# VectorE adds one v row in four to the residual itself in the first three expert rounds

**Profiler page.** One profiled execution on the slowest core, in us unless ns is written; L12 is line 12 of the kernel. 1 busy time (PEld: TensorE's weight loads), 2 busy tenths in 40 slices (PEclk: granted clock), 3 DMA queues, 4 the chain that ended last, 5 costly groups with the idle time before them and its releaser, 6 DMA issues.

```text
span 2415.6 us, 24203 instructions
## 1 busy us (share of the span) xinstructions
PE 2108.1 (87%) x7260; PEld 1239.9 (51%) x7260; DVE 1419.9 (59%) x3004; ACT 878.4 (36%) x2125; POOL 996.0 (41%) x1076
## 2 busy tenths in 40 slices
PE   7889999889999986699797989897899989877766
PEld 5667887668868643255343444343345434333322
DVE  3475455464467438976476746466755549684444
ACT  3454444554534413373233234222334323222221
POOL 0000000000000006677557647656755756777773
PEclk9999999899999889899899999999999999899999
DMA  8415546135535349899999999999999999999997
GB/s 299 170 64 180 181 153 222 70 114 193 189 140 191 141 156 413 346 401 406 412 414 409 414 414 409 413 415 410 410 417 376 404 412 403 410 409 410 409 410 291
DMA packets 172681, 754.69 MB, mean 312 GB/s; under 512 B 19184, under 2 KB 19344, under 8 KB 152736
## 3 DMA queue, kind: packets, MB, share of 16 engines
q0 software_dynamic: 148640, 544.05, 56.8%
q1 hardware_dynamic: 21584, 197.14, 22.0%
q10 hardware_dynamic: 2352, 12.24, 1.3%
HBM read 752.28 MB, written 4.22 MB: 313 GB/s over the span
## 4 chain that ended last, share of the span: by engine, by line
PE 54%; DMA 20%; DVE 10%; POOL 8%; issue 4%; ACT 2%; DVEq 1%; ACTq 0%; POOLq 0%; SPq 0%
PE ps L925 15%; DMA Z<-v,experts 15%; POOL Z L2290 8%; PE ps L670 7%; PE ps L945 7%; PE ps L672 7%; PE ps L671 7%; DMA Z<-u,experts 4%; DVE Z L1945 3%; PE ps L1000 1%; DMA ring<-panels 1%; PE ps L1065 1%; DVE ring_lo L1767 1%; PE ps L660 1%; PE ps L991 1%
## 5 line engine op out<-in xcount | busy, mean ns | idle before, releaser
L925 PE MATMUL ps<-Z 128*128 128x512 f32 x2048 | 971.1, 630 | 211.7 <-DMA Z<-v,experts 183.1
L1945 DVE CUSTOM_DVE_ANT_0 Z<-Z,ps 128x1024 f32<-128x1024 f32 x512 | 609.6, 1219 | 322.2 <-DMA Z<-u,experts 309.4
L925 PEld LDWEIGHTS ps<-Z 128*128 128x128 f32 x2048 | 403.0, 202 | 741.8 <-issue 473.3
L2290 POOL DMA_INDIRECT Z<-u,experts x512 | 482.8, 943 | 335.8 <-issue 136.1
L2290 POOL DMA_INDIRECT Z<-v,experts x512 | 489.3, 956 | 298.8 <-PE ps L925 190.0
L1767 DVE TENSOR_TENSOR ring_lo<-ring,ring_hi 128x1024 fp32r<-128x1024 f32 x212 | 247.6, 1220 | 192.8 <-ACT ring_hi L1231 192.4
L670 PE MATMUL ps<-ring_hi,xT_lo 128*128 128x512 f32 x592 | 236.9, 400 | 13.3 <-DVE xT_lo L1815 8.0
L945 PE MATMUL ps<-ring,o 128*128 128x512 f32 x560 | 247.8, 596 | 0.7 <-ACT o L1408 0.7
L671 PE MATMUL ps<-ring_lo,xT 128*128 128x512 f32 x592 | 232.5, 393 | 0.0
L672 PE MATMUL ps<-ring_hi,xT 128*128 128x512 f32 x592 | 232.2, 392 | 0.0
L1389 ACT ACTIVATE hdot<-hdot 128x4 f32<-128x4 f32 x128 | 26.4, 206 | 543.0 <-DVE hdot L1945 542.9
(11 more groups left out here) (271 smaller groups left out, 1951.4 us busy)
## 6 DMA issues: line engine op xcount, KB each, us to landing
ring<-panels SPq DMA_DIRECT2D x106, 1024.0 KB, 5.0
ring<-panels SPq DMA_DIRECT2D x40, 2048.0 KB, 10.4
Z<-u,experts POOLq DMA_INDIRECT x512, 14.4
Z<-v,experts POOLq DMA_INDIRECT x512, 15.0
gain<-gains ACTq DMA_DIRECT2D x4, 1024.0 KB, 4.8
pj<-keys ACTq DMA_DIRECT2D x4, 1024.0 KB, 8.2
bias_lines<-bias_line POOLq DMA_DIRECT2D x1, 3072.0 KB, 16.4
gain<-gains ACTq DMA_DIRECT2D x5, 512.0 KB, 6.8
```

Source lines behind the costliest of these rows:

```text
L925: last = mm(ps[:, c, :], diag[s], vrow[s][:, c * NC:(c + 1) * NC], start=slot == 0, stop=slot == SLOTS - 1)
L1945: v.tensor_tensor_reduce(out=row, in0=row, in1=dotted, scale=1.0, scalar=0.0, op0=ALU.mult, op1=ALU.add, accum_out=hdot[:, t, slot:slot + 1])\
L2290: g.indirect_dma_start(out=rows[s], out_offset=None, in_=tables[layer], in_offset=bass.IndirectOffsetOnAxis(ap=experts[:, t, slot:slot + 1 ...
```

**Timings so far.**

| | before |
|---|---|
| time, median of 3 | 2419.2 us |
| time of the profiled execution | 2417.9 us |
| its span | 2415.6 us |
| TensorE matmul busy | 2108.1 us (87%) |
| VectorE busy | 1419.9 us (59%) |
| ScalarE busy | 878.4 us (36%) |
| GpSimd busy | 996.0 us (41%) |
| moved by DMA | 754.69 MB, of it 544.05 MB in GpSimd's gathers |
| mean granted clock of TensorE | 0.951 |

**Task.**

```python
h = h + peer_ffn(rms_norm(h, ffn_norms[i]), *peer_args[i])
...
def one_chunk(args):            # 128 tokens: x, experts (128 each), gate
    xc, ec, gc = args
    h = jax.nn.gelu(jnp.einsum('ted,td->te', u[ec], xc))
    return jnp.einsum('te,ted->td', gc.astype(h.dtype) * h, v[ec])
```

**Modification.** In windows 0 to 2 the first slot of each tick (96 slots of 512) is left out of TensorE's sum and gets no diagonal matrix. VectorE multiplies its v row with the weight and adds it to `h` in place, in one instruction over 128x1024 after the dot products of the next tick. Waits and counts are split into those of VectorE's rows and those of TensorE's. Window 3 is as before.

```diff
+SUMMED = [n % SLICE == 0 and n < (len(WINDOWS) - 1) * SLOTS for n in range(len(WINDOWS) * SLOTS)]
+BY_PE = list(itertools.accumulate(not summed for summed in SUMMED))
+BY_DVE = list(itertools.accumulate(SUMMED))
...
+        def v_done(eng, n):
+
+            eng.wait_ge(v_summed if SUMMED[n] else v_used, (BY_DVE if SUMMED[n] else BY_PE)[n])
...
                 for n in range(tick * SLICE, (tick + 1) * SLICE):
                     slot, s = n % SLOTS, n % RING
-                    if slot == 0 and n > 0:
+                    if SUMMED[n]:
+                        continue
+                    first = BY_PE[n] == 1 + (BY_PE[n - slot - 1] if n > slot else 0)
+                    if first and n >= SLOTS:
                         pe.wait_ge(folded, n // SLOTS)
                     pe.wait_ge(v_landed[s], 16 * (n // RING + 1))
-                    pe.wait_ge(diag_ready, n + 1)
+                    pe.wait_ge(diag_ready, BY_PE[n])
                     for c in range(2):
                         last = mm(ps[:, c, :], diag[s], vrow[s][:, c * NC:(c + 1) * NC],
-                                  start=slot == 0, stop=slot == SLOTS - 1)
+                                  start=first, stop=slot == SLOTS - 1)
                     last.then_inc(v_used, 1)
...
                 for s in range(SLICE):
-                    f(own[:, s:s + 1], cols[:, s:s + 1], ACT.Copy, scale=gate_w[:, t, slot + s:slot + s + 1])
+                    n = tick * SLICE + s
+                    if n >= 2 * SLICE and SUMMED[n - 2 * SLICE]:
+                        act.wait_ge(v_summed, BY_DVE[n - 2 * SLICE])
+                    last = f(own[:, s:s + 1], cols[:, s:s + 1], ACT.Copy, scale=gate_w[:, t, slot + s:slot + s + 1])
+                    if SUMMED[n]:
+                        last.then_inc(weight_ready, 1)
                 act.drain()
                 for s in range(SLICE):
                     n = tick * SLICE + s
-                    if n >= RING:
-                        act.wait_ge(v_used, n - RING + 1)
+                    if SUMMED[n]:
+                        continue
+                    if n >= RING and not SUMMED[n - RING]:
+                        v_done(act, n - RING)
                     f(diag[n % RING], ident, ACT.Copy, scale=own[:, s:s + 1]).then_inc(diag_ready, 1)
...
+            def sum_row(tick):
+
+                n, t = tick * SLICE, tick // TICKS % TILES
+                dve.wait_ge(v_landed[n % RING], 16 * (n // RING + 1))
+                dve.wait_ge(weight_ready, BY_DVE[n])
+                w = n % (2 * SLICE)
+                dve.drain()
+                v.scalar_tensor_tensor(out=h[:, t, :], in0=vrow[n % RING], scalar=wslot[:, w:w + 1], in1=h[:, t, :],
+                                       op0=ALU.mult, op1=ALU.add).then_inc(v_summed, 1)
+
             def fold(window):
 
                 t = window % TILES
-                dve.wait_ge(v_used, SLOTS * (window + 1))
+                dve.wait_ge(v_used, BY_PE[SLOTS * (window + 1) - 1])
+                dve.drain()
...
             for tick in range(len(WINDOWS) * TICKS):
                 expert_dots(tick)
+                if tick > 0 and SUMMED[(tick - 1) * SLICE]:
+                    sum_row(tick - 1)
                 steps.upto(tick)
...
-                    if n >= RING:
-                        pool.wait_ge(u_used if rows is urow else v_used, n - RING + 1)
+                    if n >= RING and rows is urow:
+                        pool.wait_ge(u_used, n - RING + 1)
+                    elif n >= RING:
+                        v_done(pool, n - RING)
```

More of the change, by code:

```diff
@@ L11 @@
 from contextlib import ExitStack
+import itertools
 import math
@@ L515, in build @@
         v_used = sem("v_used")
+        v_summed = sem("v_summed")
+        weight_ready = sem("weight_ready")
         routed = sem("routed")
```

**Predicted.** The prediction took the DMA gathers, near 409 GB/s, to bound the expert windows. A 6 us gain where TensorE is shared, less 1 us at 2020 us, made 5 us: 2414 us, 8 times in 10 between 2403 and 2430.

**Outcome.** The kernel needs nearly the same time, 0.49% more.

The changed kernel takes 2429.33 us (median of 8 runs, 2426.87 to 2432.64) against 2417.74 us (8 runs, 2415.31 to 2421.64) for the kernel before on the same chip. The ratio is 1.0049, 95% interval 1.0038 to 1.0060: about 11.6 us slower. The profiled executions have spans of 2430.4 and 2415.6 us.

A forecast was written before the change was run, and what follows sets the result against it.

The forecast's parts named there:

- The gathers bound the expert windows, so most of what TensorE saves is worth nothing.: Expert windows: DMA engines at share 1.0, near 409 GB/s even where TensorE has no gap; most of its saving worth nothing.
- VectorE's work grows from 4.9 to 6.1 us in a tick that the DMA makes 10.3 us long.: Per tick: VectorE's work rises from 4.9 to 6.1 us, within about 10.3 us of DMA (4.2 MB at 409 GB/s).
- The stretch at 2020 us may cost 1 us.: At 2020 us, VectorE 87% busy: some four more passes make 39.8 of 40 us, which may cost 1 us.
- TensorE's relief wins 6 us where attention scores share it.: Stretches 1840 to 1880 and 1070 to 1100 us lose 7.5 us together against 409 GB/s; relief wins back 6 us.
- 192 matmuls of 630 ns, 121 us, go from TensorE, 5.0 to 3.8 us a tick.: TensorE, v rows: loses 192 matmuls of 630 ns, 121 us; its share per tick falls from 5.0 to 3.8 us.
- A pass costs 1.22 us.: VectorE: 96 passes over 128x1024 at 1.22 us each, priced by the dot product over the same shape, 117 us.
- If the wait for a v row holds back the dot products, 2433 us.: VectorE works in order: a wait delays dot products and u buffers; gathers held 0.15 us per pass give 2433 us.

**Why the prediction was wrong.**

The prediction was 2414 us, 5 us faster; the kernel became 11.6 us slower, and 2429.3 us lies just inside its range of 2403 to 2430 us, on the other side of the kernel before.

The main cause of the measured 11.6 us is VectorE's own list at the start of the expert windows. There it also ranks six heads of the first tile of tokens and chooses their experts; a tick with a ranked head lasted 11.02 us before, VectorE working without a gap, and 12.35 us after. In the profiled executions the first nine ticks took 104.75 us before and 115.82 us after, 11.1 us more, and the other 118 ticks 1.6 us more. With the sums of the first eight ticks' rows left out (a row of one tick is summed in the next) the kernel took 2417.64 us, level with the kernel before; with the sums of these eight rows alone it took 2426.64 us, 9.4 us more. The other 88 sums come out level, their gains paid back by losses of the same size: without the first eight, the 118 ticks behind the first nine took 1363.5 us against 1363.3 us. Held gather issues (told of below) are not the cause at the start, as GpSimd waited there for VectorE's dot products anyway (25.4 us from 930 to 1040 us, 17.9 before).

Point by point:

- "The gathers bound the expert windows, so most of what TensorE saves is worth nothing." Right for most of the time: the rate stayed at 405 to 413 GB/s in most stretches on both sides. But it was said of all the windows, and it is false in their first 100 us, where VectorE set the tick.
- "VectorE's work grows from 4.9 to 6.1 us in a tick that the DMA makes 10.3 us long." This step failed. It prices the passes at next to nothing. It compares an average of the dot products and the new pass with the tick, and leaves out what else stands in VectorE's list. Where that is a ranked head of about 6.4 us, the list was 11.0 us long, over the 10.3 already, and every pass counts in full. The stretch from 960 to 1000 us (VectorE busy 37.2 of 40 us before) was not in the sum; it and the next one lost 9.8 us by the rates. Behind the first nine ticks, too, the passes were priced at 1 us, and cost 8.5 us where TensorE was not relieved.
- "The stretch at 2020 us may cost 1 us." The place was right and the size was not: from 2000 to 2100 us the rate fell from 406 to 377 GB/s, 7.1 us by the rates, though not all of it became time, as the 118 ticks behind the first nine took only 1.6 us more. Shortly before, VectorE falls behind through several ranking ticks (ticks in which it also ranks a head) in a row, and the gathers run dry only after that, from 2060 us on (282 GB/s from 2060 to 2080), outside the stretch that was looked at.
- "TensorE's relief wins 6 us where attention scores share it." The mechanism showed: from 1800 to 1900 us the rate rose from 385 to 408 GB/s, 5.6 us, and with the first eight ticks spared to 411. But the kernel did not keep it: in that run the stretches from 1600 to 1800 and 2000 to 2100 us lost 10.5 us by the rates, more than it. With the passes cut to one column the relief was worth nothing (2421.94 us with it, 2421.55 without), and with the passes full some 6 to 7 us (2429.33 with it, 2435.35 without). It makes up for a part of what the passes cost, and is no gain that can be added to the sum. That part lies behind the start: there the passes cost 8.5 us without it and 1.6 us with it, while the first nine ticks took 115.8 us either way.
- "192 matmuls of 630 ns, 121 us, go from TensorE, 5.0 to 3.8 us a tick." The row was misread. It has 2048 matmuls for 512 slots, four a slot, and they overlap: their busy time was 971.1 us, so 96 slots are 384 matmuls and 182 us, and a tick's share was 7.6 us. Measured, 384 went and TensorE's busy time fell by 95.6 us. The forecast of the time did not rest on it.
- "A pass costs 1.22 us." Nearly right: 1.286 us by the rows, and 1.33 us of a tick's time, of which 0.27 us stayed when the pass was cut to one column.
- "If the wait for a v row holds back the dot products, 2433 us." The direction was right and the reason a lesser one. VectorE waited for v rows in front of its sums only 10.9 us in the whole kernel, and with the passes cut to one column and TensorE unrelieved, what is left of wait, drain and late release cost 4.9 us. Of it 2.2 us lie in the first nine ticks (106.99 us against 104.75). In the first eight ticks no wait is needed for the loss: VectorE was simply busy.

The lower granted clock of TensorE (0.951 before, 0.912 after) is not the cause of the 11.6 us. The sums in the first eight ticks alone left it at 0.944 and were 9.4 us slower; the passes with TensorE unrelieved had 0.943 and were 18 us slower; the other 88 sums alone brought it down to 0.924, and the kernel was level. Whether the lower clock takes back a part of what the relief gives is open: one-column passes took the same time at 0.917 with the relief and at 0.950 without it, so the two could cancel.

Left open is how what the passes cost behind the start divides between VectorE's later ranking ticks, what comes without the passes' length, and the held issues. With all ranking ticks spared and 55 sums left the kernel was level (2417.47 us), not faster.

**What to carry to other kernels.**

Work moved to an engine that is "59% busy" has to be priced tick by tick against that engine's own list: where the list alone is already longer than the tick of the shared limit, each added microsecond is a microsecond of time. Here eight such sums cost 11 us, and the other 88 came out level. Look for stretches in which the receiving engine is busy nearly all the time before the move (here 93%), and at the stretch right after them, as queues hide the loss until they run dry. Taking work from an engine that waits on the DMA anyway mostly turns busy time into waiting (here 95.6 us less of the one and 88.7 us more of the other).

**What the runs showed of the hardware.**

VectorE's sums hold up GpSimd's gather issues. Of the changed kernel, first GpSimd's timeline near 1316 us, then VectorE's (start, duration, engine and line, idle before in brackets):

```profile
1315.32 0.94 POOL L2326 DMA_INDIRECT Z<-u,experts  x1 [0.31 <-DVE hdot L1966]
1316.56 1.97 POOL L2326 DMA_INDIRECT Z<-v,experts  x1 [0.30 <-issue]
```
```profile
1315.10 1.22 DVE L1966 CUSTOM_DVE_ANT_0 Z<-Z,ps 128x1024 f32<-128x1024 f32 x1
1316.44 1.28 DVE L1977 SCALAR_TENSOR_TENSOR h<-Z,wslot,h 128x1024 f32<-128x1024 f32 x1
```

The issue that begins inside the sum takes 1.97 us in place of 0.94; the one that begins inside a dot product, which has one operand in PSUM, takes 0.94. This case is the longest: 79 issues of the kernel that begin inside a sum take more than 1.0 us (1.01 to 1.97), and each of them ends 0.80 to 0.83 us after the sum does, so the wait is what was left of the sum. Four that begin within 0.08 us of the sum's start take 0.93 or 0.94 us and are not held. Of the issues that begin inside a dot product, over 400, none takes more than 0.95 us. Over the kernel the 1024 issues grew from 972.1 to 1012.5 us, 0.42 us for each of the 96 sums (35 us of it in the issues that begin inside one), and with the sums cut to one column they stayed at about 973 us (486.6 + 486.4). A tick has eight issues, 1.24 us apart, 9.9 us of the DMA's 10.3, so 0.42 us more leaves GpSimd nothing with which to catch up. The median from issue to landing fell from 14.4 and 15.0 us (u and v) to 12.5 and 12.7, and stayed at 14.3 and 14.5 with one column: fewer rows stand in the queue when the full passes run. What this alone costs in time was not measured apart.

The Trainium skill, page "SBUF — State Buffer", section "SBUF: two separate sides", states that VectorE and GpSimd share one pair of ports to the SBUF as an exclusive lock: a VectorE operation with two SBUF inputs takes it against a GpSimd operation that reads the SBUF, and whichever of the two starts first has the pair for its whole instruction. The sum reads `h` and its v row from the SBUF, and the gather's issue reads its row numbers (`experts`) there. The trace agrees that issues wait for the end of a sum (up to 1.97 us against 0.94) and that none waits for a dot product. Which of the two had the pair in the four that begin almost together with the sum cannot be read from the records.
